# Own buffers for the last LRU column's gates, softplus steps moved back, and unread products in TensorE's waits

**Profiler page.** The page is one execution under the profiler, slowest core; times in us unless marked ns, Lnnn a source line. Parts: engine busy times, 40 slices in busy tenths (PEclk is TensorE's granted clock), DMA queues, the critical chain, the costliest instruction groups (busy, mean ns, idle before and its releaser), DMA issues.

```text
span 332.5 us, 3968 instructions; the slowest of 8 cores (327.8 to 332.5 us)
## 1 busy us (share of the span) xinstructions
PE 304.5 (92%) x1352; PEld 143.6 (43%) x1352; DVE 125.0 (38%) x209; ACT 112.0 (34%) x160; POOL 21.8 (7%) x23
## 2 busy tenths in 40 slices
PE   0999799999999999969998899979998999999992
PEld 0554353626265646332333335756542333344331
DVE  2779866754647558666211213120112000000003
ACT  2621468582758373569020212220202200002000
POOL 0089600000000000000000000000000000000000
PEclk9999989999999999996888688888886888888888
DMA  6999999999999999999999999999999999999301
GB/s 165 311 353 339 345 347 336 351 313 328 320 353 341 345 342 346 335 350 322 332 324 343 351 340 343 347 344 312 324 331 338 320 319 350 340 343 338 139 0 32
DMA packets 16531, 103.52 MB, mean 311 GB/s; under 512 B 1888, under 2 KB 2400, under 8 KB 5760
## 3 DMA queue, kind: packets, MB, share of 16 engines
q1 hardware_dynamic: 15856, 101.40, 90.5%
q0 software_dynamic: 288, 1.57, 1.3%
q10 hardware_dynamic: 368, 0.30, 0.3%
HBM read 103.00 MB, written 0.26 MB: 311 GB/s over the span
## 4 chain that ended last, share of the span: by engine, by line
PE 78%; DVE 8%; DMA 4%; issue 4%; ACT 3%; SPq 1%; DVEq 0%; ACTq 0%
PE ps L438 43%; PE ps L537 11%; PE ps L452 5%; DMA ring<-weights 4%; PE ps L549 3%; PE ps L707 3%; PE ps L678 3%; PE ps L693 3%; PE ps L483 2%; PE ps L464 2%; DVE v L1054 1%; DVE soft L1008 1%; PE ps L470 1%; SPq L366 1%; PE ps L478 1%
## 5 line engine op out<-in xcount | busy, mean ns | idle before, releaser
L438 PE MATMUL ps<-ring,x_t 128*64 128x512 f32 (+1 forms) x192 | 48.9, 678 | 0.6 <-DVE x_t L1187 0.6
L438 PE MATMUL ps<-ring,x_near 128*64 128x512 f32 x176 | 41.5, 601 | 0.0
L438 PEld LDWEIGHTS ps<-ring,x_t 128*64 128x64 f32 x192 | 16.9, 163 | 30.4 <-issue 30.4
L438 PEld LDWEIGHTS ps<-ring,x_near 128*64 128x64 f32 x176 | 11.2, 136 | 26.2 <-issue 26.2
L1054 DVE SCALAR_TENSOR_TENSOR v<-zl,par,v 128x512 f32<-128x512 f32 x24 | 20.7, 861 | 3.1 <-ACT v L812 1.5
L537 PE MATMUL ps<-x_h,w_h 128*128 128x512 f32 x64 | 18.4, 423 | 2.9 <-DVE w_l L980 2.9
L1231 DVE TENSOR_TENSOR hid<-ps,silu 128x512 f32<-128x512 f32 (+1 forms) x3 | 1.9, 647 | 46.9 <-PE ps L438 46.9
L771 ACT ACTIVATE w_h<-ring 128x1024 fp32r<-128x1024 f32 x8 | 8.5, 1061 | 30.7 <-PE ps L537 17.0
L1163 DVE BATCH_NORM_STATS2 stats<-ps 128x6 f32<-128x512 f32 x3 | 2.1, 699 | 42.5 <-PE ps L761 24.1
L537 PE MATMUL ps<-x_l,w_h 128*128 128x512 f32 x64 | 17.5, 410 | 0.0
L537 PE MATMUL ps<-x_h,w_l 128*128 128x512 f32 x64 | 16.7, 396 | 0.0
(11 more groups left out here) (198 smaller groups left out, 409.2 us busy)
## 6 DMA issues: line engine op xcount, KB each, us to landing
ring<-weights SPq DMA_DIRECT2D x69, 1024.0 KB, 19.4
late_ring<-weights SPq DMA_DIRECT2D x12, 1024.0 KB, 10.8
ring<-weights SPq DMA_DIRECT2D x8, 768.0 KB, 7.6
ring<-weights SPq DMA_DIRECT2D x9, 512.0 KB, 21.9
early_ring<-weights SPq DMA_DIRECT2D x2, 1024.0 KB, 27.0
x_raw<-x_window SPq DMA_DIRECT2D x4, 416.0 KB, 9.7
mem<-mem_rows POOLq DMA_DIRECT2D x1, 1024.0 KB, 11.4
rate<-rate_w SPq DMA_DIRECT2D x1, 512.0 KB, 14.4
```

The costliest lines, as they stand in the source:

```text
L438: ins = nc.tensor.matmul(ps[half * T:(half + 1) * T, bank, 0:w], stationary(2 * u + k2), src[:, at:at + w], start=start and k2 == 0, stop= ...
```

**Starting point.**

- median of 3 runs: 335.66 us (334.34 to 336.69)
- profiled execution: 334.08 us
- its slowest core's span: 332.5 us (cores: 327.8 to 332.5)
- TensorE (PE) busy: 304.5 us, 92% of the span
- VectorE (DVE) busy: 125.0 us, 38%
- ScalarE (ACT) busy: 112.0 us, 34%
- GpSimd (POOL) busy: 21.8 us, 7%
- DMA: 103.52 MB, mean 311 GB/s
- mean granted TensorE clock: 0.884 of full speed
- chain that ended last: PE 78%, DVE 8%, DMA 4%, issue 4%, ACT 3%

**Reference program.**

```python
def rg_lru(u, conv_w, conv_b, w_r, b_r, w_i, b_i, lam):
    v = causal_depthwise_conv(u, conv_w) + conv_b
    ...
    r = sigmoid(vh @ w_r + b_r)
    i = sigmoid(vh @ w_i + b_i)
    log_a = -LRU_C * r * softplus(-lam)
    a = exp(log_a)
    bterm = sqrt(-expm1(2.0 * log_a)) * (i * v)
    h[t] = a[t] * h[t-1] + bterm[t]          # an associative scan

def hybrid_mixer(x, ...):
    z = x @ w_in + b_in
    z_pool, z_lru, z_b, z_c, z_h, z_gate = split(z)
    y_pool = multiscale_pool(z_pool, pool_w, pool_scale)
    y_lru = rg_lru(z_lru, ...) @ lru_w_out
    y_conv = (z_b * causal_depthwise_conv(z_c * z_h, sconv_w)) @ sconv_w_out
    gates = sigmoid(z_gate)                  # three per channel
    return (gates[0] * y_pool + gates[1] * y_lru + gates[2] * y_conv) @ w_mix_out

def reference(x, mem, ...):
    x = layer_norm(ALPHA * x + hybrid_mixer(x, ...))
    x = layer_norm(ALPHA * x + memory_cross_attention(x, mem, ...))   # 4 heads, softmax
    return layer_norm(ALPHA * x + swiglu(x, ...))
```

**Patch.** The gates and the scan's inputs of column 7 go to buffers that are free by then (`zl`, `p_tok`, `b_tok`) in place of `r`, `i` and `a`, so its gates wait for the transposes of those buffers and no longer for the scan of column 6. The copy of the transposed pool tokens moves ahead of the root of column 6, and the bias of `b` moves ahead of its scan. The last 12 softplus steps move from behind `v` of column 0 to behind `v` of column 1. A function `at_work` issues float32 products of 64 stationary columns by 288, whose results nothing reads: 3 at the first norm, 1 at the second, 3 and 2 around the softmax's transposes. The four at the start are the same as before.

```diff
--- before.py
+++ after.py
@@ -311,6 +311,11 @@
 
             return unit_used, UNIT_NO[name, u] + 1
 
+        def homes(m):
+            return (zl[:, 0, 0:SEQ], p_tok[:], b_tok[:]) if m == KT - 1 else (r[:], i[:], a[:])
         def jh(k):
 
             return 2 * (k % JT) + k // JT
@@ -519,6 +524,12 @@
                         repeated(j, GATE_BANK[j], stop=False)
                     product(name, u, GATE_BANK[j], own, stop=last)
 
+            def at_work(bank, n):
+                for k in range(n):
+                    nc.tensor.matmul(ps[0:T, bank, 0:3 * (NEAR + T)], own(k), x_near[:, 0:3, :], start=True, stop=True)
             def lru_columns(m):
 
 
@@ -557,10 +568,8 @@
                 ins = nc.tensor.matmul(ps[:, COUNT_BANK, 0:GROUPS * T], early_picks[:, P:2 * P],
                                        part[:, 0:GROUPS * T], start=part is rows_h, stop=part is rows_l)
             ins.then_inc(count_full, 1)
-
             pe.wait_ge(near_in, 16)
-            for k in range(WARM_PRODUCTS):
-                nc.tensor.matmul(ps[0:T, WARM_BANK, 0:3 * (NEAR + T)], own(k), x_near[:, 0:3, :], start=True, stop=True)
+            at_work(WARM_BANK, WARM_PRODUCTS)
             for m in range(KT):
                 lru_columns(m)
                 for n, unit in enumerate(FILLER[FILLED[m]:FILLED[m + 1]]):
@@ -644,6 +653,9 @@
                 nc.tensor.matmul(ps[:, bank, 2:4], pair_diff, mean_var[:], start=True, stop=True).then_inc(pair_full, 1)
                 if n == 1:
                     repeated(R_B, GB_BANKS[1]).then_inc(gb_full, 1)
+                    at_work(turned[0], 1)
+                if n == 0:
+                    at_work(MT_BANKS[0], 3)
                 if turned is not None:
                     for part in range(2):
                         pe.wait_ge(ln_step, LN * n + NORMED + part)
@@ -694,6 +706,7 @@
                                            qk_t[:, jh(k), 2 * s2:2 * s2 + 2, :].rearrange("p h t -> p (h t)"),
                                            mem_t[:, k, :], start=k == 0, stop=k == KT - 1)
                 ins.then_inc(score_full, 1)
+            at_work(PM_BANKS[2], 3)
             for s2 in range(2):
                 pe.wait_ge(prob_done, s2 + 1)
                 for mt in range(MT):
@@ -701,6 +714,7 @@
                     ins = nc.tensor.transpose(ps[:, PROBT_BANK, at:at + P], prob[:, s2, mt * P:(mt + 1) * P], ident)
             ins.then_inc(probt_full, 1)
 
+            at_work(PM_BANKS[2], 2)
             pe.wait_ge(probt_copied, 1)
             for k in range(KT):
                 for mt in range(MT):
@@ -814,20 +828,23 @@
 
             def gates(m):
 
-                if m:
+                rm, im, am = homes(m)
+                if m == KT - 1:
+                    act.wait_ge(bt_full, 1)
+                elif m:
                     act.wait_ge(scan_done, m)
                 act.wait_ge(ri_full, 2 * m + 1)
-                nc.scalar.activation(r[:], ps[:, R_BANK, :], ACT.Sigmoid,
+                nc.scalar.activation(rm, ps[:, R_BANK, :], ACT.Sigmoid,
                                      bias=par[:, RB, m:m + 1]).then_inc(r_done, 1)
                 act.wait_ge(ri_full, 2 * m + 2)
-                nc.scalar.activation(i[:], ps[:, I_BANK, :], ACT.Sigmoid,
+                nc.scalar.activation(im, ps[:, I_BANK, :], ACT.Sigmoid,
                                      bias=par[:, IB, m:m + 1]).then_inc(i_done, 1)
                 if m == 0:
                     act.wait_ge(soft_step, SOFT)
                 act.wait_ge(r_done, m + 1)
-                nc.scalar.activation(a[:], r[:], ACT.Exp, scale=soft[:, 1, m:m + 1]).then_inc(a_done, 1)
+                nc.scalar.activation(am, rm, ACT.Exp, scale=soft[:, 1, m:m + 1]).then_inc(a_done, 1)
                 act.wait_ge(a_done, m + 1)
-                nc.scalar.activation(r[:], r[:], ACT.Tanh,
+                nc.scalar.activation(rm, rm, ACT.Tanh,
                                      scale=soft[:, 0, m:m + 1]).then_inc(tanh_done, 1)
 
             def root(m):
@@ -877,11 +894,13 @@
                     keep_own(m - 2)
                 if m:
                     gates(m - 1)
+                if m == KT - 1:
+                    act.wait_ge(pt_full, 1)
+                    copy(p_t.rearrange("p k t -> p (k t)"), ps[:, PT_BANK, :]).then_inc(pt_copied, 1)
+                if m:
                     root(m - 1)
-            act.wait_ge(pt_full, 1)
-            copy(p_t.rearrange("p k t -> p (k t)"), ps[:, PT_BANK, :]).then_inc(pt_copied, 1)
+            gates(KT - 1)
             keep_own(KT - 2)
-            gates(KT - 1)
             root(KT - 1)
             gate_values(2)
             table_of_root()
@@ -1060,8 +1079,11 @@
             def recurrence(m):
 
                 b = m % 2
-                rm, im, am, sm = r[:], i[:], a[:], s[:]
+                rm, im, am = homes(m)
+                sm = s[:]
                 dve.wait_ge(tanh_done, m + 1)
+                if m == KT - 1:
+                    dve.wait_ge(scan_done, m)
                 nc.vector.tensor_scalar(sm, rm, TINY, None, ALU.max).then_inc(lru_step, 1)
                 dve.wait_ge(v_done, m + 1)
                 nc.vector.tensor_tensor(im, im, v[:, b, :], ALU.mult).then_inc(lru_step, 1)
@@ -1108,9 +1130,11 @@
                     nc.vector.tensor_tensor(conv, conv, conv_tmp[:], ALU.add).then_inc(sc_step, 1)
                     dve.wait_ge(sc_step, 9 + 2 * tap)
 
-            def gated_conv():
+            def biased_b():
                 dve.wait_ge(bt_full, 1)
                 nc.vector.tensor_tensor(conv_tmp[:], tiles(BT_BANK), each_token(par[:, B_B, :]), ALU.add).then_inc(sc_step, 1)
+            def gated_conv():
                 dve.wait_ge(sc_step, 14)
                 by_half = conv_tmp[:].rearrange("p (j f) t -> p j f t", f=2)
                 for half in range(2):
@@ -1125,9 +1149,12 @@
                     biased(ct_full, CT_BANKS, B_C, ch)
                     short_conv()
                 v_tile(m)
-                if m == 0:
+                if m == 1:
                     rates_end()
-                else:
+                if m == KT - 1:
+                    biased_b()
+                if m:
                     recurrence(m - 1)
             gated_conv()
             recurrence(KT - 1)
```

**Predicted.** TensorE, busy for 92% of the span, was taken as the bound, with up to some 12 us to gain before it meets the weights. Savings of 4.1 + 4.4 + 0.7 + 0.3 - 0.4 = 9.1 us gave 327 us, range 323.5 to 331.

**After the run.** Run time went down by 3.2%.

| | before | changed |
|---|---|---|
| median | 336.18 us of 4 runs (334.34 to 341.84) | 325.12 us of 4 runs (323.71 to 325.49) |
| ratio of the two | | 0.9683, 95% interval 0.9605 to 0.976 |
| profiled execution, slowest core's span | 332.5 us | 323.3 us |
| mean granted clock of that core | 0.884 | 0.941 |
| PE busy | 304.5 us | 293.1 us |

By the ratio the change is worth 0.0317 x 336.18 = 10.7 us. Waits of PE in the changed kernel, answering to the earlier trace rows: us in total, times, longest.

A forecast was written before the change was run, and what follows sets the result against it.

The forecast's parts named there:

- some 12 us of room: End of the kernel: transfers stop at about 311 us, products go on 14 us; TensorE can gain up to some 12 us.
- Softplus steps moved back: Split of column 2's weights: PE's wait of 2.5 us and 1.6 us of slow clock go, together 4.1 us.
- Buffers of their own for the last column: End of the columns: the 2.6 us wait for the last `i` and 1.5 us or more of slow clock go, about 4.4 us.
- Unread products: Norms and softmax: filled waits win 0.7 us behind the first norm, 0.3 at the second; overrun at the softmax loses 0.4.
- the sum of 9.1 us: Whole kernel: 4.1 + 4.4 + 0.7 + 0.3 - 0.4 = 9.1 us off, less a little for small delays.
- That the clock does not fall at the softmax: At the softmax the clock was taken not to fall, so the unread products win nothing there.
- The overrun there: Softmax: the two products ahead of the short wait for the copy outlast it, costing some 0.4 us.
- The way to no gain: After the columns: TensorE granted 0.75, not 0.81, over 160 us; costs 12 us, about 338 us; within 1% had chance 0.07.

**Why the prediction was right on the time, and where its sum was wrong.**

**The main cause.** The measured gain of about 10.7 us comes from TensorE, which on cores with a low granted clock ended some 10 us behind the transfers, and which the change brings back to them. The transfers are a floor, at a span of about 322 us per core: in one session cores whose clock averaged over 0.95 ended at 321.7 us with the kernel before, at 321.9 with the change less its unread products and at 321.9 with 15 us of TensorE's work taken out besides, while in a later session 4.2 MB less to load brought it forward by 11.7 us. In the profiled runs of the measured comparison all eight cores of the kernel before had a mean clock of 0.88 to 0.91 and ended at 327.8 to 332.5 us; with the change they had 0.94 to 0.99 and ended at 320.1 to 323.3. Of the parts, the last column's own buffers brought cores at a mean clock of 0.90 from 328.7 to 326.1 us, and the softplus steps on top of them brought such cores to 323.3, 1.4 us above the floor.

**That TensorE sets the end before the change, and has some 12 us of room: right, with the room somewhat too large.** The forecast read this from the transfers' stop at about 311 us with 14 us of products behind it. In the changed kernel TensorE waits 9.6 us for weights, so it used all of the room, and that was 9.2 us on the slowest core (332.5 to 323.3): the last weights are there at 309.1 us, and 7 us of products behind them remain.

**Softplus steps moved back, forecast 4.1 us: right.** The third column starts 4.0 us earlier. At a low clock, with these steps where they were and without the unread products, the second norm came at 240.3 us in place of 236.1, 4.2 us.

**Buffers of their own for the last column, forecast 4.4 us: too small on the slowest core.** In the changed kernel the first norm came 12.0 us earlier (179.91 to 167.90), and 8.0 of them are left for this term when the 4.0 of the softplus steps are taken off. With these buffers alone the second norm came at 240.3 us against 247.4, 7.1 us. The forecast counted the wait of 2.6 us, and of the ten slow microseconds behind it only what they lay under 0.81, 1.5 us; against the 1.00 that came they are worth 10 x (1 - 0.69) = 3.1. Not counted was that the clock is back at 1.00 for the whole way to the first norm, where it had been at 0.81 from about 161 us; with these buffers alone that level began at 185 us. This is the core of the forecast's profile: on two of the eight cores of the kernel before the clock was 1.00 from 160 to 170 us in spite of the same wait, and against one of them the gain at the second norm is only 1.2 us (241.5 to 240.3).

**Unread products, forecast 0.7 + 0.3 us won and 0.4 us lost: too small between the norms, and worth at most 1.4 us at the end.** The forecast held the clock at 0.81 all the way from 160 us and let the products win only the slow stretches behind the norms. In the changed kernel the clock stayed at 2.4 GHz through the first norm and the softmax, and the way from norm to norm took 225.62 - 167.90 = 57.7 us in place of 67.5. These 9.8 us are the term that was mis-sized, at 1.0. How much of it the products bring depends on the core: without them two of eight cores stayed at 0.81 behind the first norm and took 67.4 and 67.6 us, the other six came back to 1.00 and took 59.4 to 60.1, so there the products are worth 2.4 us and not 9.8. Nor do they always hold the clock: in one later execution of the changed kernel four cores were at 0.81 from 165 to 168 us and took 67.1 to 68.7. What decides this was not found. In the measured comparison the 9.8 us did not show: of 21.8 us of lead at the second norm 9.2 are left at the end; 9.1 of the other 12.6 are waits for weights behind that norm. Without the unread products the second norm came at 236.1 us on a core at the low clock, and the kernel took 325.2 us, where the changed kernel took 325.1 in another session; its cores at the low clock ended at 323.3 us against 321.9 at the high one. So the sum of 9.1 us came close by luck, because it lay near what the transfers leave, not because its terms were all right: as measured up to the second norm they are 4.0 + 8.0 + 9.8 = 21.8 us, cut by the transfers to 9.2 in the span.

**That the clock does not fall at the softmax: wrong for six of the eight cores.** It was read from one of the other two. Core 5 of the same profiled run of before shows the fall, right behind its softmax, whose last wait ends at 212.07 us (windows of 10 us; the granted clock is third from the end):

```profile
200.00:210.00 10.00, 8.49 (x33) 6.84 (x32) 2.31 (x7) 2.48 (x6) 0.00 (x0) 0.81 1.00 350
210.00:220.00 10.00, 8.81 (x29) 7.00 (x30) 1.21 (x3) 1.19 (x2) 0.00 (x0) 0.71 1.01 347
```

The overrun there was forecast at 0.4 us: the two products occupy the chain for 1.11 us where the wait for the copy had lasted 0.83, so 0.28.

**The way to no gain, that TensorE is granted less once its rests are gone: did not come.** The mean grant rose from 0.884 to 0.941 on the slowest core.

**What to carry to other kernels.**

Find the floor before adding up savings: when transfers fill their engines from start to end, the room is the work that is left behind the last of them, and savings beyond that turn into waits for data. Look at all cores and their granted clock, since the slowest core may be bound by another thing than the rest; here TensorE on cores at a low clock and the transfers on the others. Where both are near, the gain of one change depends on the clock that the cores get in that session, so compare cores at like clock, and cross-check with one run that takes work away and one that takes bytes away.

**What the runs showed of the hardware.**

The long stretch at a mean clock of 0.81 is a level, not a mixture that shows in the windows: before the change, each of 12 windows of half a microsecond from 170 to 176 us has 0.81. In most of the cores looked at it began behind a wait of TensorE, a fall to 0.50 and a return to 1.00: at about 161 us before on core 2 and at 188 on core 5, at 181 without the unread products on core 4, and at about 239 in the changed kernel on core 0. On other cores it never came. And in one later execution of the changed kernel it came without such a fall: on cores 2 to 5, at 1.00 in every window of 10 us from 130 to 160 us, the clock went straight to 0.81 at 165 to 168 us. In the changed kernel's profiled run, cores 4 and 6, of one die, after the same fall at the second norm:

```profile
240.00:250.00 10.00, 10.00 (x42) 3.45 (x40) 0.69 (x1) 1.88 (x2) 0.00 (x0) 0.81 1.01 339
```

```profile
240.00:250.00 10.00, 10.00 (x50) 3.67 (x48) 0.69 (x1) 1.88 (x2) 0.00 (x0) 1.00 0.99 331
```

Core 4 does 42 matmuls where core 6 does 50, and yet they end at 320.4 and 320.1 us: once more the transfers. What decides which cores come back to the full clock was not found.

The Trainium skill, page "TensorE: Matmul & The Clock Gate", section "Part 1: The HAM clock gate", tells of a peak-current limiter that holds a die's clock at 13/16, which is 0.8125, once three of its cores run dense matmuls. The level agrees with the 0.81 of the trace. That it takes the whole die does not: cores 4 and 6 above differ, and core 6 stayed at 1.00.

With all eight cores loading, the transfers of the changed kernel's slowest core ran at 326 to 351 GB/s in every fortieth of the span from 16 to 299 us. The Trainium skill, page "HBM Reference", section "Specifications (TRN2)", gives about 358 GB/s per core when both cores of a pair load; the trace lies 2 to 9% under it.
